# The dot products with u rows read x from PSUM in three of the mixing stages

## The diff under test

In the stages that mix tiles 1, 3 and 6, PE multiplies `e_x` by the identity at the start of the stage, which puts a copy into the two PSUM banks `e_ff`; a semaphore tells DVE, which waits for it once, ahead of the first dot product. The dot products of these stages then read x from the banks. The products are still written over the u row in SBUF. All other stages keep reading x from SBUF. The two banks are declared as one tensor.

```diff
@@ class Plan
         self.early = early
+        self.spread = bool(u) and not tail and mixed is not None
@@ class Experts
-        self.ff = [ctx.enter_context(nc.psum_tensor(f"e_ff{i}", [P, 512], F32)) for i in range(2)]
+        self.both = ctx.enter_context(nc.psum_tensor("e_ff", [P, D], F32))
+        self.ff = [self.both[:, i * 512:(i + 1) * 512] for i in range(2)]
@@ def vector
             self.landed(v, "u", n)
-            v.tensor_tensor_reduce(out=self.ring[0:U, i, :], in0=self.ring[0:U, i, :], in1=self.x[0:U, :], scale=1.0,
+            if p.spread and n == p.u0:
+                v.wait_ge(S["spread"], 1)
+            x = self.both if p.spread else self.x
+            v.tensor_tensor_reduce(out=self.ring[0:U, i, :], in0=self.ring[0:U, i, :], in1=x[0:U, :], scale=1.0,
                                    scalar=0.0, op0=ALU.mult, op1=ALU.add, accum_out=self.dots[0:U, n:n + 1]).then_inc(S["dot"], 1)
@@ def tensor_start
         self.nc.tensor.transpose(bank[:, 0:P], self.idx_f[:], self.B["ident"][:, :]).then_inc(self.S["idx_turned"], 1)
+        if self.plan.spread:
+
+            for i in range(2):
+                last = self.nc.tensor.matmul(self.ff[i][:, :], self.B["ident"][:, :], self.x[:, i * 512:(i + 1) * 512], start=True,
+                                             stop=True, skip_group_check=True)
+            last.then_inc(self.S["spread"], 1)
```

More of the change, by code:

```diff
@@ L2137 @@
     names = ["dot", "act_done", "weight", "strip", "v_used", "idx_turned", "idx_taken", "turned", "w_taken", "ff_init",
-             "ff_free", "y_room", "y_chain", "y_pre", "y_out", "taken"]
+             "ff_free", "y_room", "y_chain", "y_pre", "y_out", "taken", "spread"]
     def __init__(self, nc, ctx):
```

## The computation

```python
def block(xb):                                   # 128 tokens
    ...                                          # the top 128 expert indices of each token: idx, and their gates
    gate = jax.nn.softmax(cv, axis=-1)
    act = jax.nn.gelu(jnp.einsum('thkd,td->thk', u_tab[idx], xb).astype(jnp.float32), approximate=False)
    return jnp.einsum('thk,thkd->td', (gate * act).astype(xb.dtype), v_tab[idx])
```

## Where the time went without the edit

| what | before |
|---|---|
| median time of three runs | 4828.34 us |
| span of the profiled execution | 4955.7 us |
| PE busy | 3399.3 us (69%) |
| DVE busy | 3059.1 us (62%) |
| POOL busy | 2651.5 us (54%) |
| ACT busy | 723.4 us (15%) |
| u gathers issued on POOL (line 2219), 1024 | 1326.9 us |
| dot products with u rows on DVE (line 2283), 1024 | 1221.1 us |

### Profiler output for the unedited kernel

How to read it: one execution, slowest core, us unless ns; L and a number is a source line. 1 busy time by engine, 2 the same in 40 slices (tenths; PEclk the granted TensorE clock), 3 DMA queues, 4 the chain that set the end, 5 groups by cost and what they waited for, 6 DMA issues and landing times. The chain is left out here.

```text
span 4955.7 us, 52951 instructions
## 1 busy us (share of the span) xinstructions
PE 3399.3 (69%) x17745; PEld 1953.7 (39%) x17745; DVE 3059.1 (62%) x6832; ACT 723.4 (15%) x2596; POOL 2651.5 (54%) x2240
## 2 busy tenths in 40 slices
PE   7978476699786575656689988657656654565416
PEld 6675362354452551343244445255235212321101
DVE  5635896498444895577468744489557746664270
ACT  2141210111310210201022131021021011000000
POOL 1000476566543675676545643367568657736664
PEclk9988668799988777777899998877777776677658
DMA  5553588899867899999989876779999998879897
GB/s 202 188 195 120 190 266 331 329 395 349 329 226 288 284 324 359 360 323 335 362 309 361 313 283 225 294 279 323 360 349 327 363 344 291 305 286 371 325 355 280
DMA packets 460859, 1498.92 MB, mean 302 GB/s; under 512 B 53232, under 2 KB 115504, under 8 KB 448016
## 3 DMA queue, kind: packets, MB, share of 16 engines
q0 software_dynamic: 317952, 1141.01, 63.3%
q1 hardware_dynamic: 121424, 331.93, 18.0%
q10 hardware_dynamic: 21216, 22.61, 1.4%
HBM read 1456.60 MB, written 55.52 MB: 305 GB/s over the span
## 5 line engine op out<-in xcount | busy, mean ns | idle before, releaser
L2219 POOL DMA_INDIRECT e_ring<-peer_u,e_idx x1024 | 1326.9, 1296 | 904.4 <-issue 386.5
L2219 POOL DMA_INDIRECT e_ring<-peer_v,e_idxT x1024 | 1118.3, 1092 | 850.2 <-PE e_ff L2385 432.3
L2283 DVE CUSTOM_DVE_ANT_0 e_ring<-e_ring,e_x 128x1024 f32<-128x1024 f32 x1024 | 1221.1, 1228 | 269.9 <-DMA e_ring<-peer_u,e_idx 247.6
L2385 PE MATMUL e_ff<-e_ring,e_strips 128*32 128x512 f32 x4096 | 660.1, 776 | 533.6 <-DMA e_ring<-peer_v,e_idxT 372.5
L391 PE MATMUL p_ps<-p_hT,p_w 128*128 128x256 f32 (+2 forms) x1728 | 565.7, 482 | 0.0
L2385 PEld LDWEIGHTS e_ff<-e_ring,e_strips 128*32 128x32 f32 x4096 | 145.9, 129 | 935.0 <-issue 931.5
L391 PEld LDWEIGHTS p_ps<-p_hT,p_w 128*128 128x128 f32 x1728 | 326.8, 194 | 205.5 <-issue 125.2
L414 PE MATMUL p_ps<-p_w,p_hT 128*128 128x512 f32 (+1 forms) x576 | 249.6, 596 | 0.0
L1353 PE MATMUL bank<-X,atp 128*128 128x128 f32 (+1 forms) x1120 | 170.5, 305 | 100.9 <-DVE XT L1797 61.7
L1367 PE MATMUL bank<-T,XT 128*128 128x128 f32 (+1 forms) x1088 | 166.5, 303 | 98.9 <-DVE T L1805 97.0
L1560 PE MATMUL bank<-wbuf,kqb 128*128 128x512 f32 (+1 forms) x448 | 210.3, 618 | 0.0
(11 more groups left out here) (396 smaller groups left out, 4999.9 us busy)
## 6 DMA issues: line engine op xcount, KB each, us to landing
p_w<-w_in SPq DMA_DIRECT2D x156, 512.0 KB, 3.6
wbuf<-wc SPq DMA_DIRECT2D x56, 1024.0 KB
wbuf<-w_out SPq DMA_DIRECT2D x40, 1024.0 KB
e_ring<-peer_v,e_idxT POOLq DMA_INDIRECT x1104
atp<-w_out SPq DMA_DIRECT2D x16, 1024.0 KB, 11.2
kb_kdec<-w_out SPq DMA_DIRECT2D x16, 1024.0 KB
atp<-wc SPq DMA_DIRECT2D x16, 1024.0 KB, 8.7
e_ring<-peer_u,e_idx POOLq DMA_INDIRECT x1024
```

The costliest lines, as they stand in the source:

```text
L2219: g.indirect_dma_start(out=self.ring[:, plan.slot(i), :], out_offset=None, in_=table[:, :], in_offset=at, bounds_check=NEXP - 1, oob_is_er ...
L2283: v.tensor_tensor_reduce(out=self.ring[0:U, i, :], in0=self.ring[0:U, i, :], in1=self.x[0:U, :], scale=1.0, scalar=0.0, op0=ALU.mult, op1= ...
L2385: last = nc.tensor.matmul(self.ff[i][32 * j:32 * j + 32, :], self.strips[:, p.strip_of[t] % NSTRIP, j, 31 - s:63 - s], self.ring[:, self.s ...
```

## A guess before measuring

VectorE was taken to set the pace in the three stages, its queue shared by dot products and the mixer's elementwise work. Saving 6 us per stage, 18 us together, gave 4811 us, range 4790 to 4832 us.

## On the chip

The edit saved 0.53% of the run time.

The changed kernel takes 4797.95 us (median of six runs, 4794.05 to 4810.59) against 4829.43 us (4817.21 to 4839.55) for the kernel before. The ratio is 0.9947, with a 95% interval of 0.9928 to 0.9966: a gain of 25.6 us (4829.43 x 0.0053), between 16 and 35 us. The two medians lie 31.5 us apart; the gain is taken from the ratio, which comes with an interval.

What follows compares the result with a forecast made beforehand.

Steps and rivals of the forecast that it cites:

- The shorter gathers: GpSimd's u gathers, three stages: issue 1389 to 989 ns, some 0.4 us x 128 = 51 us less per stage, mostly off the path.
- The change makes no dot product shorter: VectorE's dot products: 1219 ns each with x in PSUM, 1230 ns in SBUF; the excess may give back 1 us per stage.
- The waits for u rows: VectorE waiting for u rows to land: 9.7, 10.0 and 9.6 us in the three stages; 6 us per stage taken off.
- the 1 us of the dot products: VectorE's dot products in each stage: their excess of some 10 ns each may give back 1 us per stage.
- the forecast's 18 us: Total predicted saving over the three stages, 6 us in each, mainly from VectorE's waits for u rows.
- TensorE's copy costs nothing: Start of each stage: the two added matrix products fall where VectorE has other work and cost nothing.
- The way to a slower kernel: Earlier gathers crowd the same stage's weight loads; TensorE waits some 8 us per stage, 4852 us; slower by over 0.3%: chance 0.07.
- the v rows that follow: After each stage's dot products: the v rows start earlier by the time saved; no separate size given.

## Afterwards

### Why the prediction was right in its range and partly wrong in its steps

The forecast was 4811 us, 17 us faster, within 4790 to 4832; the kernel takes 4797.95 us, and by the ratio of 0.9947 it is 25.6 us faster (16 to 35).

The main cause: with x in PSUM, VectorE's dot products and GpSimd no longer hold each other up. With TensorE's copy and its wait kept and x read from SBUF, the kernel took 4830.13 us, a ratio of 1.0005 (0.9989 to 1.0021): without the read from PSUM nothing is gained. Between that kernel and the changed one the three stages become 21.8 us shorter up to their last dot product (777.6 to 755.8 us). The lengths run from a stage's start, and the traces split the difference in three: 9.7 us of VectorE's own busy time, 7.0 us of waits for u rows, and 3.9 us of waits for TensorE, with 1.2 us spread over small waits.

**The shorter gathers: right.** The forecast took some 0.4 us per gather, from 1389 ns beside dot products out of SBUF to 989 ns beside dot products out of PSUM, and said that most of it lies off the path. The gathers of the three stages came to 1009 to 1026 ns, and GpSimd's wait for VectorE to free buffers grew from 42.0 to 76.3 us in the stage that mixes tile 3. The timelines show the two engines at work. GpSimd with x read from SBUF, beside dot products that follow each other every 1.14 us:

```profile
615.56 1.95 POOL L2221 DMA_INDIRECT e_ring<-peer_u,e_idx  x1 [0.31 <-DVE e_dots L2288]
617.81 1.99 POOL L2221 DMA_INDIRECT e_ring<-peer_u,e_idx  x1 [0.30 <-DVE e_dots L2288]
```

and with x read from PSUM, beside dot products at the same pace:

```profile
613.11 0.99 POOL L2221 DMA_INDIRECT e_ring<-peer_u,e_idx  x1 [0.30 <-DVE e_dots L2288]
614.41 0.99 POOL L2221 DMA_INDIRECT e_ring<-peer_u,e_idx  x1 [0.30 <-DVE e_dots L2288]
```

A gather takes 1.00 us longer, nearly one dot product, while these read both operands from SBUF. The Trainium skill (SBUF — State Buffer, Who interferes with whom) states that a VectorE instruction with two SBUF inputs contends with a GpSimd instruction that reads SBUF, and that one with at most one SBUF input, outside VectorE's 2-port modes, does not; the trace agrees, 1.99 against 0.99 us for a gather, which takes its row numbers from `e_idx` in SBUF.

**"The change makes no dot product shorter": the step that failed.** The forecast compared means of 1230 and 1219 ns and gave this term 1 us per stage. VectorE's own time fell by 3.2 us per stage (229.3 to 226.1), 3.1 of them in the dot products. The mean of 128 hid one dot product of 2.5 to 3.5 us in each stage, with the others at about 1.22 us, held up by GpSimd's elementwise product of the gate z. VectorE and GpSimd with x read from SBUF:

```profile
609.75 3.46 DVE L2288 CUSTOM_DVE_ANT_0 e_ring<-e_ring,e_x 128x1024 f32<-128x1024 f32 x1
```

```profile
609.75 2.36 POOL L1200 TENSOR_TENSOR z<-z,dn_g 128x1024 f32<-128x1024 f32 x1
```

and with x read from PSUM, where the same two meet and neither waits:

```profile
609.58 1.21 DVE L2288 CUSTOM_DVE_ANT_0 e_ring<-e_ring,e_ff 128x1024 f32<-128x1024 f32 x1
```

```profile
609.23 2.38 POOL L1200 TENSOR_TENSOR z<-z,dn_g 128x1024 f32<-128x1024 f32 x1
```

With that product left out of the three stages and x still read from SBUF, VectorE's busy time there fell by 6.0 us (687.9 to 682.0, in one execution), and no dot product over 1.3 us was left.

**The waits for u rows: right in kind, too large.** Of 29 us the forecast took 6 us per stage off, net of what stays and with the 1 us of the dot products in it. The waits fell by 2.3 us per stage against the kernel with TensorE's copy and x read from SBUF (24.4 to 17.4 us in all), and by 3.6 against the profile before (28.2 us for the same 384 dot products). Slowed back by a fill to one gather in 1.65 us, with all else as changed, GpSimd made VectorE wait 22.5 us, the stages grew by 5.0 us, and the kernel took 4816.55 us (ratio 0.9969, 0.9949 to 0.9990). So this path is real, but not nearly all of the gain hangs on it: about a quarter of the shortening in the traces, and 10.6 of 25.6 us in the total time, which is less sure, as the intervals of the two ratios overlap.

**What the forecast missed beside that.** The mixer's mask is copied on GpSimd behind the stage's first gathers, and TensorE waits for it. With the change it waits 15.3 us in the three stages, not 17.6, and VectorE's wait for the products that follow fell by 3.9 us, from 29.8 to 25.9. With a small copy added on GpSimd after every u gather TensorE waited 25.4 us for the mask (8.0 + 9.4 + 8.0) and VectorE 35.4 us for those products, which shows the link. That the forecast's 18 us came near the 21.8 us in the traces is luck: two terms that were too small (VectorE's own instructions, and this one) made up for the one that was too large.

**TensorE's copy costs nothing: right** (1.0005 with the copy alone). **The way to a slower kernel,** earlier gathers that crowd the weight loads, did not come: the DMA share in the three stretches rose only from 0.83, 0.89 and 0.89 to 0.85, 0.91 and 0.90, and in neither trace does TensorE wait for a weight load in these stages.

Still open: the 21.8 us end at the last dot product, and the difference to 25.6 us is within the interval. Whether the v rows that follow, which the forecast had start earlier, gained too isn't shown. The two profiled executions are only 10.7 us apart in their whole span, as the changed kernel's took 11.1 us longer outside the three stretches; from the third stage's last dot product to the end, the profiled executions took anything from 1389 to 1398 us, that of the kernel before, which was slower throughout, left aside.

### What to carry to other kernels

When VectorE and GpSimd work side by side, look at the longest and the most frequent durations of an instruction, not at its mean: one dot product of 3.46 us among others of about 1.22 us, and gathers that came mostly at 0.99 or near 1.99 us, told of two engines that wait for each other inside instructions, where it does not show as a wait. An operand that is read many times can be copied into free PSUM banks by TensorE, whose copy did not show in the time here (ratio 1.0005). Before a gain is booked on an engine with slack, follow what else stands in its queue: here a copy of 0.3 us behind twelve gathers was what TensorE waited for.

### What the runs showed of the hardware that was not expected

The hold-up goes both ways. GpSimd's product of 2.36 us on SBUF stopped a dot product out of SBUF for its whole length (both start at 609.75 us, and the dot product takes 3.46 us, about 2.36 + 1.1), while the dot product out of PSUM took 1.21 us beside the same product.

With x read from PSUM the waits for u rows rise slowly with the time from one gather to the next, and then steeply: 17.4 us over the three stages at one gather in 1.30 us, 19.3 at one in 1.49, 22.5 at one in 1.65, and 83.9 (28.9 + 27.1 + 27.9) at one in 2.04. VectorE, with its other work in between, got through a stage's 128 dot products in some 240 us with the change, one in about 1.9 us, and only the last of these paces is slower than that.
